# Order of the first transfers, and the conditioning product in halves of columns

**Trace summary.** How to read it: one execution, slowest core, us unless ns; L and a number is a source line. 1 busy time by engine, 2 the same in 40 slices (tenths; PEclk the granted TensorE clock), 3 DMA queues, 4 the chain that set the end, 5 groups by cost and what they waited for, 6 DMA issues and landing times.

```text
span 790.9 us, 12312 instructions
## 1 busy us (share of the span) xinstructions
PE 707.1 (89%) x4722; PEld 556.0 (70%) x4722; DVE 577.7 (73%) x834; ACT 430.7 (54%) x596; POOL 58.7 (7%) x90
## 2 busy tenths in 40 slices
PE   2699979899988998999999699999999999999870
PEld 1477878688757877885445677888888888788630
DVE  2549676677778244666386898999989999899665
ACT  1546864445121453654012377888888888888510
POOL 3050000000001000004200300000000000000400
PEclk9699989999999999999999699999999999999995
DMA  9995589799761735117901999999999999999511
GB/s 332 345 314 183 195 318 367 272 370 394 306 213 42 266 107 213 59 51 73 400 14 38 400 406 395 398 397 398 398 397 400 400 401 399 400 398 372 171 73 53
DMA packets 91508, 220.06 MB, mean 278 GB/s; under 512 B 3336, under 2 KB 3632, under 8 KB 91456
## 3 DMA queue, kind: packets, MB, share of 16 engines
q1 hardware_dynamic: 84512, 197.66, 67.0%
q0 software_dynamic: 6528, 21.56, 8.8%
q10 hardware_dynamic: 415, 0.14, 0.1%
HBM read 179.99 MB, written 39.36 MB: 277 GB/s over the span
## 4 chain that ended last, share of the span: by engine, by line
PE 72%; DVE 10%; DMA 7%; ACT 6%; issue 3%; POOL 1%; SPq 0%; DVEq 0%; ACTq 0%
PE ps L1128 69%; DMA ring<-in_w_ada 3%; DMA arena<-in_w_up 2%; PE ps L1514 1%; DMA slot_rows<-arena,small 1%; ACT w_hi L803 1%; PE ps L1533 1%; POOL slot_rows L729 1%; DMA ring<-in_w_gate 1%; ACT w_hi L1027 1%; DVE small L1952 1%; DVE picked_rows L2210 1%; DVE w_lo L1675 1%; DVE arena L1956 0%; DVE arena L1957 0%
## 5 line engine op out<-in xcount | busy, mean ns | idle before, releaser
L2129 DVE TENSOR_TENSOR w_lo<-arena,w_hi 128x1024 fp32r<-128x1024 f32 x96 | 114.7, 1220 | 11.8 <-ACT w_hi L1027 10.7
L2129 DVE TENSOR_TENSOR w_lo<-ring,w_hi 128x1024 fp32r<-128x1024 f32 x96 | 114.8, 1221 | 9.8 <-ACT w_hi L1027 8.9
L1027 ACT ACTIVATE w_hi<-ring 128x1024 fp32r<-128x1024 f32 x96 | 100.6, 1063 | 22.1 <-PE ps L1128 19.0
L1027 ACT ACTIVATE w_hi<-arena 128x1024 fp32r<-128x1024 f32 x96 | 100.7, 1064 | 17.5 <-PE ps L1128 13.7
L1128 PE MATMUL ps<-h_hi,w_lo 128*128 128x384 f32 x288 | 103.3, 359 | 5.5 <-DVE w_lo L1675 4.4
L1128 PE MATMUL ps<-w_hi,slot_tokens_lo 128*128 128x512 f32 x256 | 102.7, 401 | 0.7 <-DVE w_lo L2129 0.7
L1128 PE MATMUL ps<-w_hi,slot_tokens_hi 128*128 128x512 f32 x256 | 100.2, 391 | 0.0
L1128 PE MATMUL ps<-w_lo,slot_tokens_hi 128*128 128x512 f32 x256 | 99.8, 390 | 0.0
L1128 PE MATMUL ps<-h_lo,w_hi 128*128 128x384 f32 x288 | 98.3, 341 | 0.0
L1128 PE MATMUL ps<-h_hi,w_hi 128*128 128x384 f32 x288 | 98.0, 340 | 0.0
L1675 DVE TENSOR_TENSOR w_lo<-ring,w_hi 128x1024 fp32r<-128x1024 f32 x44 | 53.7, 1225 | 32.8 <-ACT w_hi L803 31.9
(11 more groups left out here) (352 smaller groups left out, 1118.5 us busy)
## 6 DMA issues: line engine op xcount, KB each, us to landing
slot_rows<-arena SPq DMA_DIRECT2D x12, 2048.0 KB, 16.9
ring<-in_w_in SPq DMA_DIRECT2D x11, 2048.0 KB, 12.1
ring<-in_w_ada SPq DMA_DIRECT2D x10, 2048.0 KB, 10.0
ring<-in_w_gate SPq DMA_DIRECT2D x8, 2048.0 KB, 18.3
ring<-in_w_up SPq DMA_DIRECT2D x8, 2048.0 KB, 19.2
ring<-in_w_down SPq DMA_DIRECT2D x8, 2048.0 KB, 15.2
arena<-in_w_gate SPq DMA_DIRECT2D x8, 2048.0 KB, 18.3
arena<-in_w_down SPq DMA_DIRECT2D x8, 2048.0 KB, 15.1
```

The costliest lines, as they stand in the source:

```text
L1027: act.activation(w_hi[:, at_ % 4, :], raw[:, q * QUARTER:(q + 1) * QUARTER], ACT.Copy).then_inc(S["hi_ready"], 1)
L2129: tt(w_lo[:, at_ % 4, :], raw[:, q * QUARTER:(q + 1) * QUARTER], w_hi[:, at_ % 4, :].bitcast(F32), ALU.subtract).then_inc(S["lo_dve"], 1)
```

**Starting point.**

| | before |
|---|---|
| median of 3 runs | 796.22 us (794.62 to 797.02) |
| profiled execution, its own time | 792.69 us |
| its span | 790.9 us |
| PE busy | 707.1 us, 89% of the span |
| DVE busy | 577.7 us, 73% |
| ACT busy | 430.7 us, 54% |
| DMA | 220.06 MB, mean 278 GB/s |
| chain that ended last | PE 72%, DVE 10%, DMA 7%, ACT 6%, issue 3% |

**Task.**

```python
mod_ctx = jnp.einsum('d,lde->le', jax.nn.silu(c_ctx), w_ada) + b_ada       # 1024 -> 6 * 1024
mod_lat = jnp.einsum('bd,lde->lbe', jax.nn.silu(c), w_ada) + b_ada[:, None]
xp = x_prompt
xs = x_sample + _grid_pos_embed(x_sample.shape[1]).astype(x_sample.dtype)
# in the layer, for each of the two groups of tokens:
sh1, sc1, g1, sh2, sc2, g2 = jnp.split(mod, 6, axis=-1)
h = x * (1 + sc1) + sh1
z = jnp.einsum('btd,de->bte', h, w_in) + b_in                              # 1024 -> 11 * 512 + 16
... # three mixers on the columns of z, output projection, layer norm
x = _layer_norm(ALPHA * x + g1 * y, ln1_g, ln1_b)
f = _moe(x * (1 + sc2) + sh2, w_router, b_router, w_gate, w_up, w_down)
x = _layer_norm(ALPHA * x + g2 * f, ln2_g, ln2_b)
```

**Change tried.** The x rows and the positions leave GpSimd's queue and are issued by SyncE, behind the two first pieces of w_ada and ahead of the rx piece. The transfer of the 16 gate columns of w_in moves behind those of the recurrent block weights in GpSimd's queue, which wait for pieces 1 and 3 of w_ada. In the list, `ada_row` 2, both `ada_col` and `h` 0 now stand ahead of the transposes of x. VectorE adds the positions in two halves of the width, after `h` 0. In `ada_row` the four 32-row groups of a bank hold two halves of the columns by two halves of k, 256 columns wide, so 16 products of 256 columns replace 8 of 512, and `ada_col` takes 2 products of 4 columns for 4 of 2.

```diff
--- before.py
+++ after.py
@@ -100,8 +100,8 @@
 
 def schedule():
 
-    steps = [("cond",), ("ada_row", 0), ("rows",)] + [("xT", 0, half) for half in range(2)] + [("ada_row", 2)]
-    steps += [("xT", i, 0) for i in range(1, NT)] + [("ada_col", 0), ("ada_col", 2), ("h", 0)]
+    steps = [("cond",), ("ada_row", 0), ("rows",), ("ada_row", 2), ("ada_col", 0), ("ada_col", 2), ("h", 0)]
+    steps += [("xT", 0, half) for half in range(2)] + [("xT", i, 0) for i in range(1, NT)]
     for k in range(4):
         steps += [("tile", k), ("first", k)]
     steps += [("part", 0, 0, 1), ("part", 0, 1, 2), ("part", 1, 0, 2)] + [("xT", i, 1) for i in range(1, NT)] + [("ada_row", 1), ("part", 0, 2, 3), ("part", 1, 2, 3)]
@@ -317,7 +317,7 @@
         colsB = carve(B_ROWS)
         modc = carve(96).rearrange("p (v s) -> p v s", s=2)
         sc1p = carve(16).rearrange("p (v s) -> p v s", s=2)
-        stream_sel = carve(2)
+        group_sel = carve(4)
         h_fin = carve(8).rearrange("p (d c) -> p d c", d=2)
         lb = carve(8)
         om_lb = carve(8)
@@ -528,6 +528,10 @@
                 slot_free(n)
                 if what == "ada":
                     piece(n, ada_v[:, :, name * G:(name + 1) * G], KD)
+                    if n == 1:
+                        sp.dma_start(x_in[:, 0, :], a["x_prompt"][0]).then_inc(S["x_in"], 16)
+                        sp.dma_start(x_in[:, 1:3, :], a["x_sample"][0].rearrange("(i p) d -> p i d", p=P)).then_inc(S["x_in"], 16)
+                        sp.dma_start(pos_in, a["pos"].rearrange("(i p) d -> p i d", p=P)).then_inc(S["pos_in"], 16)
                 else:
                     piece(n, win_v[:, :, WIN_COL[name] * G:(WIN_COL[name] + 1) * G], KD)
                     if n == 2:
@@ -636,10 +640,6 @@
         @block.gpsimd
         def _(pool):
             pool.dma_start(ident, a["consts"][:, 0:128]).then_inc(S["consts_in"], 16)
-            pool.dma_start(x_in[:, 0, :], a["x_prompt"][0]).then_inc(S["x_in"], 16)
-            pool.dma_start(x_in[:, 1:3, :], a["x_sample"][0].rearrange("(i p) d -> p i d", p=P)).then_inc(S["x_in"], 16)
-            pool.dma_start(pos_in, a["pos"].rearrange("(i p) d -> p i d", p=P)).then_inc(S["pos_in"], 16)
-            pool.dma_start(gate_w, a["w_in"][0, :, GATE_OFF:D_IN].rearrange("(k p) n -> p k n", p=P)).then_inc(S["gate_w_in"], 16)
             pool.memset(gcols, 0.0).then_inc(S["gcol_zeroed"], 1)
             pool.wait_ge(S["gcol_zeroed"], 1)
             for d in range(2):
@@ -656,6 +656,7 @@
                     for b in range(2):
                         src = a[name][0, d].rearrange("(c b) i e -> b i c e", b=2)[b]
                         pool.dma_start(w_bd[d][64 * b:64 * b + 64, g, :, 64 * b:64 * b + 64], src).then_inc(S["lru_w_in"], 16)
+            pool.dma_start(gate_w, a["w_in"][0, :, GATE_OFF:D_IN].rearrange("(k p) n -> p k n", p=P)).then_inc(S["gate_w_in"], 16)
 
             pool.dma_start(w_router, a["w_router"].rearrange("(k p) n -> p k n", p=P)).then_inc(S["mini_in"], 16)
             for d in range(2):
@@ -837,14 +838,16 @@
                         act.activation(nsp, nsp, ACT.Exp, scale=-1.0).then_inc(S["lam_exp"], 1)
                 elif kind == "ada_row":
                     act.wait_ge(S["z_ready"], Z_READY[job])
-                    act.activation(ada_rows[:, job[1] // 2 % 2 if job[1] < 4 else job[1] % 2, :], bank, ACT.Identity).then_inc(S["z_taken"], 1)
+                    act.activation(ada_rows[:, job[1] // 2 % 2 if job[1] < 4 else job[1] % 2, 0:256], bank[:, 0:256], ACT.Identity).then_inc(S["z_taken"], 1)
                 elif kind == "ada_col":
                     act.wait_ge(S["z_ready"], Z_READY[job])
-                    act.activation(modc[:, 4 * job[1]:4 * job[1] + 4, :], bank[:, 0:8].rearrange("p (c s) -> p c s", s=2),
-                                   ACT.Identity).then_inc(S["z_taken"], 1)
+                    act.activation(modc[:, 4 * job[1]:4 * job[1] + 4, :].rearrange("p (c x) s -> p c x s", x=2),
+                                   bank[:, 0:8].rearrange("p (x c s) -> p c x s", x=2, c=2), ACT.Identity).then_inc(S["z_taken"], 1)
                 elif kind == "tile":
                     k = job[1]
                     act.wait_ge(S["mod1_ready"], k // 4 + 1)
+                    sem, value = TAKEN[("xT", NT - 1, k // 4)]
+                    act.wait_ge(S[sem], value)
                     for s, (t0, t1) in enumerate(SPANS):
                         act.activation(HH[:, k, t0:t1], hT[:, k, t0:t1], ACT.Identity, bias=modc[:, k, s:s + 1],
                                        scale=sc1p[:, k, s:s + 1]).then_inc(S["h_hi"], 1)
@@ -1240,6 +1243,8 @@
                         pe.wait_ge(S["x_in"], 32)
                     if i == 1 and half == 0:
                         pe.wait_ge(S["pos_added"], 1)
+                    if i == 1 and half == 1:
+                        pe.wait_ge(S["pos_added"], 2)
                     for k in range(4):
                         last = pe.transpose(bank[:, k * P:(k + 1) * P], x_in[:, i, (4 * half + k) * P:(4 * half + k + 1) * P], ident)
                     last.then_inc(S["z_ready"], 1)
@@ -1255,10 +1260,10 @@
                         p = PIECES.index(("ada", job[1]))
                         full(p)
                         w = [slot(p, KD)[:, k, :] for k in range(KD)]
-                    for r in range(2):
+                    for kk in range(4):
                         for j in range(4):
-                            k = 4 * r + j
-                            last = mm(bank[32 * j:32 * j + 32, :], silu_w[:, 2 * k:2 * k + 32], w[k], r == 0, r == 1)
+                            k, cols = 4 * (j % 2) + kk, slice(256 * (j // 2), 256 * (j // 2) + 256)
+                            last = mm(bank[32 * j:32 * j + 32, 0:256], silu_w[:, 2 * k:2 * k + 32], w[k][:, cols], kk == 0, kk == 3)
                     last.then_inc(S["z_ready"], 1)
                 elif kind == "ada_col":
 
@@ -1266,8 +1271,8 @@
                     pe.wait_ge(S[sem], value)
                     pe.wait_ge(S["sel_ready"], 1)
                     b = job[1] // 2 % 2 if job[1] < 4 else job[1] % 2
-                    for c in range(4):
-                        last = mm(bank[:, 2 * c:2 * c + 2], ada_rows[:, b, c * P:(c + 1) * P], stream_sel)
+                    for x in range(2):
+                        last = mm(bank[:, 4 * x:4 * x + 4], ada_rows[:, b, x * P:(x + 1) * P], group_sel)
                     last.then_inc(S["z_ready"], 1)
                 elif kind == "gates":
                     pe.wait_ge(S["gate_w_in"], 16)
@@ -1629,13 +1634,9 @@
             step(dve.memset(zero_tile, 0.0), "zero_tile")
             step(dve.memset(ps[:, 5:8, :], 0.0), "banks_cleared")
             dve.wait_ge(S["consts_in"], 16)
-            step(dve.tensor_reduce(stream_sel, ident.rearrange("p (j m) -> p m j", m=32)[:, 0:2, :], AX.X, ALU.add), "sel_ready")
+            step(dve.tensor_reduce(group_sel.rearrange("p (c s) -> p c s", s=2), ident.rearrange("p (c r m) -> p c m r", c=2, r=2)[:, :, 0:2, :],
+                                   AX.X, ALU.add), "sel_ready")
             step(dve.tensor_reduce(ident_blocks, ident.rearrange("p (j t) -> p t j", t=32), AX.X, ALU.add))
-
-            dve.wait_ge(S["x_in"], 32)
-            dve.wait_ge(S["pos_in"], 16)
-            step(tt(x_in[:, 1:3, :], x_in[:, 1:3, :], pos_in, ALU.add), "pos_added")
-
 
             dve.wait_ge(S["cols_ready"], 1)
             taken_by_act(("rows",))
@@ -1704,6 +1705,12 @@
                 kind = job[0]
                 if kind == "h":
                     modulated(job[1])
+                    if job[1] == 0:
+                        dve.wait_ge(S["x_in"], 32)
+                        dve.wait_ge(S["pos_in"], 16)
+                        for half in range(2):
+                            cols = slice(512 * half, 512 * half + 512)
+                            step(tt(x_in[:, 1:3, cols], x_in[:, 1:3, cols], pos_in[:, :, cols], ALU.add), "pos_added")
                 elif kind == "tile":
                     tile(job[1])
                 elif kind == "first":
```

**Effect.** The kernel now needs 0.59% less time.

The change makes the kernel faster by 0.6%: 790.94 us (787.70 to 793.86, 20 runs) beside 794.66 us before (792.17 to 799.08, 20 runs), ratio 0.9941 (95% interval 0.9926 to 0.9956). The two medians lie 3.7 us apart; the ratio, which compares runs of the same chip, makes 4.7 us. The profiled execution of after took 791.24 us, that of before 792.69 us; the pair of traces thus shows less of a difference (1.4 us) than the medians do, and times are judged by the medians.

What follows compares the result with a forecast made beforehand. The prediction took the kernel to be bound by DMA at its start and mostly by PE later. From 796.2 us it took off 6 us and 2 us, giving 788 us, range 784.5 to 792.5 us.

Steps and rivals of the forecast that it cites:

- The first term: At the kernel's start: the first projection product, at 33.85 us before, would start at about 27.9 us, 6 us sooner.
- piece 3 of w_ada and the gate columns would not hold the kernel up: After the first product: piece 3's product would come at 37.9 us, 43.91 before, losing little; gate product wanted near 55 us.
- The way to a slower end that was named: At the gate product: gate columns land so late that it stands until 66 us, giving about 799 us; slower: chance 0.04.
- The second term: Ten later pieces of w_ada: each column job halves from 1.05 us, saving some 0.5 us; counted as 2 us in all.
- From there the chain is mostly PE, and the shift should reach the end: After piece 3's product: PE mostly sets the chain, so the earlier start, 6 us, should last to the kernel's end.

**Why the prediction was right in its direction and too large in its size.**

The kernel was forecast at 788 us, 8.2 us under the 796.2 us known then; it took 790.94 us, within the range, beside a kernel before that came to 794.66 us over 20 runs: 3.7 us less by the medians, 4.7 us by the ratio of 0.9941. The direction and the mechanism of the start held; the gain came to about half. That the time lies within the range is in part luck, since the kernel before was itself 1.6 us faster than was known.

**Main cause of the gain: the order of the first transfers and jobs.** Before, piece 2 of w_ada shared the DMA engines with x and the positions, landed at 21.95 us, and everything else stood in line behind it. Now w_ada and x are worked off while the rx piece (the first projection weights) is still coming, and the first projection product starts at 29.15 us instead of 33.85 us. With the order changed alone, and the products as before, it started at 29.47 us and the kernel took 788.14 us beside 792.21 us, ratio 0.9954, against 0.9941 for the whole change.

**The first term, 6 us sooner at the first projection product: right in kind, 4.7 us in size.** What was mis-sized is the landing of the rx piece, put near 25.4 us from 8.9 MB at 390 GB/s; it landed at 26.67 us. The rates were as expected (187, 377, 390, 410 and 387 GB/s in the first five stretches of 5 us make 8.8 MB by 25 us, and 387 GB/s up to 26.67 us makes 9.4 MB): half a megabyte of other transfers went ahead of its last bytes. The transfers in front of it were late already: the product with piece 2 of w_ada waited for it until 14.94 us (forecast 13 us), and VectorE for the positions until 21.34 us (forecast 20 us). The two passes behind the landing took 1.07 and 1.24 us, as estimated.

**That piece 3 of w_ada and the gate columns would not hold the kernel up: right.** The product with piece 3 came 4.7 us sooner (39.17 us for 43.91 us). The way to a slower end that was named, a wait for the gate columns, did not occur: their product started at 55.65 us with no idle time ahead of it, 5.25 us sooner than before.

**The second term, 2 us from shorter column products: right in its net size, by luck.** A column product takes 0.61 us for 1.05 us, a row product as long as before, and with the two products halved alone the kernel took 790.74 us beside 792.21 us, ratio 0.9973, which is 2.1 us. But that is what is left after a cost that the prediction did not have. That cost was priced in the kernel before at a ratio of 1.0032; added back, it makes the halves worth some 4 to 5 us, an estimate from these two ratios. In the old order 1.8 us of that came ahead of the first projection product (32.05 us instead of 33.85 us), where in the new order these products no longer hold it up.

**The step that failed: "From there the chain is mostly PE, and the shift should reach the end".** The halves add 144 TensorE instructions ahead of the first job of small block scores (192 records of 32 x 32), and the place where the next 16 KB piece of instructions begins moves from the 130th to the 186th of these records. TensorE stands idle there 4.20 us instead of 2.29 us, and the granted clock from 140 to 160 us falls from 0.91 to 0.83. That it waits for the instructions is seen in all eight traces: it goes on 1.20 to 1.43 us after a 16 KB packet of the instruction queue has landed. That the place of the boundaries costs time was shown by moving it alone. Tiny products of zeros in TensorE's idle start, 144 instructions, made the kernel before slower by 2.7 us (ratio 1.0032, interval 1.0012 to 1.0052; gap 4.51 us). In the change, 112 such instructions, which put the place back, gave ratios of 0.9917 and 0.9894 (gaps 1.71 and 1.39 us), and 256 of them, which leave it where it was, 0.9927 (gap 4.37 us), 3.35 us above the 112 on the same chip. With the place put back the change is worth 6.3 to 8.3 us by the medians, near the 8.2 us of the forecast.

Four things stay open. The first is whether the whole cost arises in these block scores. The tiny products move all later boundaries with the first one, and those leave gaps of up to 1.34 us. In the trace of the kernel before with 144 such instructions the block scores ended 2.83 us late, yet at 430 us the kernel was 0.69 us late. The second is the one pair of traces of before and after: there the lead was 7.7 us ahead of the block scores, 5.7 us behind them, 2.9 us at 359 us, 0.5 us at 430 us and 1.4 us at the end, so more was lost later than in this job. Of that, 1.7 us is a stretch at a lower clock near 420 us, which goes with the execution, 0.7 us the second load of x, and the gaps at later boundaries are 1.3 us longer in sum; the rest was not traced to a cause. The third is why the wait is some 2 us longer when 186 dense records go ahead of it and not 130: in the four long gaps the packet starts 2.00 to 2.27 us after TensorE has stopped, in the four short ones 0.04 to 0.79 us before, but what holds it back was not tried. The fourth is how much of the first product's lead is lost later: the order alone kept 5.1 us in its one trace (span 785.8 us for 790.9 us) but 3.6 us by the ratio, whose interval reaches from 2.1 to 5.1 us.

**What to carry to other kernels.**

Put first transfers into one queue in the order in which their jobs need them, and order the jobs so that all else is done when the last of the transfers lands: on a DMA that is full, the gain is the work that no longer stands behind the last byte. When an edit changes the number of instructions of a busy engine, compare the idle times put down to "issue" in both traces, and try the same kernel with a few empty instructions in front, before the edit is credited or blamed. An edit that is worth 2 to 4 us can be hidden, or made up, by where the pieces of instructions begin.

**What the runs showed of the hardware that was not expected.**

A stretch of small matmuls can outrun its instruction stream: 130 records of 32 x 32 took 1.31 us, and then TensorE stood for 1.39 to 2.29 us, or after 186 records, in 1.78 us, for 4.20 to 4.55 us. In every kernel the gap ended at TensorE's instruction number 1729, 1985 or 2241, counted in the records from 0, which are 256 apart, and 1.20 to 1.43 us after the end of a 16 KB packet of the instruction queue (33 packets, 0.54 MB before). Later boundaries left gaps of up to 1.34 us. The Trainium skill says in "Runtime: NRT & Kernel Launch", section "Instruction fetch mechanics", that instructions come in blocks of 16 KiB, 256 instructions, and that the cost of crossing a boundary is "mostly hidden". The traces agree with the size of the blocks; that the crossing is hidden does not hold in this stretch, where it took up to 4.55 us.

Executions of one kernel also differ by 0.8% with the granted clock: of the 20 runs of the change, the one with the shortest span, 785.9 us, has a mean clock of 0.956, the one with the longest, 792.1 us, 0.945. One trace of each kernel can thus be 2 us away from its median, as here that of before was.
